# A two-block transformer kernel: the order of the opening transfers, of the first norm, and the memory of six modulation chunks

## The chip, the cores and the metric

The kernel is one program on one core of one Trainium2 chip. The metric is the device time of the whole program in microseconds (us), from one execution to the next within about a microsecond here. "Before" is the kernel as it stands, "the changed kernel" the one with the diff below.

## The reference

Two blocks work on a stream `x` of 256 tokens and a context stream `ctx` of 256 tokens, both 1,024 features wide. Only the very start of the first block is touched by the change. Cut to that:

```
sc, scc = silu(c), silu(c_ctx)
mod  = (sc  @ ada_w[0] + ada_b[0]) -> 9 sections of 1024     # for x
modc = (scc @ ada_w[0] + ada_b[0]) -> 9 sections of 1024     # for ctx
n  = rms_norm(h) * (1 + mod[1]) + mod[0]                     # h = x, and the same with modc for ctx
h  = h + 0.5 * mod[2] * (silu(n @ Wg) * (n @ Wu)) @ W_out    # first feed-forward, D_FF = 2816
... the mixer, a second feed-forward, a second layer, a second block
```

## The kernel before, in words

**Layout.** Features lie on the 128 partitions, so `h` is a tile of 8 feature tiles (k = 0 to 7) by 512 tokens (256 of `x`, 256 of `ctx`). Weights stream from memory in chunks of 128 x 2048 numbers (1 MB). Every large product is made from three products of rounded parts: `n` is split into `n_hi` and `n_lo`, a weight chunk into `w_hi` (ScalarE, a copy, `split_hi`) and `w_lo` (the chunk less `w_hi`, on VectorE in `split_lo`, or on GpSimd in `split_lo_pool`). TensorE then adds `w_hi*n_hi`, `w_hi*n_lo` and `w_lo*n_hi` into a bank.

**Who sets the order.** A `Plan` is written once by `compose`: a list of steps. Each of the five engine programs then walks the list and issues its own part of each step, in order, with waits on semaphores. So the order in which Python code adds steps is the order in which every engine issues them; nothing is reordered later. SyncE issues all DMAs on one queue, in the order of the list. There are 4 raw buffers (`raw0` to `raw3`); a load into one waits until the chunk that was in it has been split or multiplied.

**The opening.** `begin` loads the constants (`matrices`), the small vectors (`vectors`), and `h` (`tokens`, 2 MB in one transfer). ScalarE squares the 8 feature tiles; TensorE sums each square over the partitions (`sum_square`, 32 output columns). `rstd_steps` turns the sums into 1/rms: ScalarE copies the sums (`rstd_sums`), TensorE transposes and adds them (`rstd`), ScalarE takes a root, VectorE a reciprocal, TensorE spreads the result over a bank (`rstd_wide`).

**Modulation.** The scale (section 1) and shift (section 0) of the first norm are 8 chunks of `ada`, a chunk for two feature tiles each. For a chunk TensorE multiplies it with silu(c) (`mod_rows`, 8 matmuls), ScalarE copies the row, TensorE turns it into a column (`mod_turn`), VectorE adds its parts and the bias. Only then can VectorE scale the feature tiles (`norm_scale`), ScalarE make `n_hi`, VectorE make `n_lo` (`norm_split`).

**The first products.** `first_inward` multiplies two chunks of `ffn_in` (chunk 0 and chunk 1) with `n`, feature tile by feature tile, while the norm goes on in pairs of feature tiles, q = 0 to 3. For one feature tile that is 12 matmuls (2 chunks, 2 halves, 3 parts). `first_ffn` sets the order: scale and shift of pair q+1 are made on TensorE ahead of the products of pair q. After the four pairs the feed-forward goes on in a steady pattern (`hidden`): one chunk of `ada` for later sections (8 matmuls) and one chunk of `ffn_in` (48 matmuls), again and again.

Tiles `a_hi` and `a_lo` hold the feed-forward's hidden features, and are first written after the first products.

## Time and profile before

| what | value |
|---|---|
| device time, median of 3 runs | 2586.79 us (2586.43 to 2587.62) |
| the profiled execution's own time | 2589.93 us |
| its span | 2588.1 us |
| TensorE busy | 2441.9 us, 94% of the span |
| VectorE, ScalarE, GpSimd busy | 1150.8, 972.4, 227.4 us |

"Busy" is the time in which an engine had an instruction at work. The profile also has a chain of work that ended last, a time line of every engine and DMA queue, and tables of busy time by stretch with the clock that TensorE was granted, as a share of 2.4 GHz.

### The profile page before, as it was taken

How to read it: one execution, taken by the hardware profiler on the slowest of the kernel's cores; microseconds unless marked ns; L12 is line 12 of the kernel's file. 1: busy time of each engine (PE TensorE's matmuls, PEld its weight loads, DVE VectorE, ACT ScalarE, POOL GpSimd, SP SyncE). 2: the span in 40 equal slices, each digit the busy share in tenths (PEclk: the TensorE clock that was granted, in tenths of full speed). 3: DMA queues.
4: the chain of work that ended last, by engine and by line, in shares of the span. 5: the costliest groups of instructions: out<-in, count | busy, mean ns of one | idle time of the engine just before them, and what ended most of it. 6: DMA issues, size and time to landing. Idle time of an engine off the chain costs nothing.

```text
span 2588.1 us, 35270 instructions
## 1 busy us (share of the span) xinstructions
PE 2441.9 (94%) x14874; PEld 1991.0 (77%) x14874; DVE 1150.8 (44%) x1938; ACT 972.4 (38%) x1513; POOL 227.4 (9%) x82
## 2 busy tenths in 40 slices
PE   7999999999889999999999999989999977988997
PEld 4777777887667778877777887569997865767997
DVE  3322333345654333334233334845554566633664
ACT  4222223344333222223222323654444644644543
POOL 0000000001000000000000002120002463123000
PEclk8999999999989999999999999989998998989999
DMA  7445443214433443223445332124652201113452
GB/s 274 176 168 202 175 163 110 98 66 171 146 123 146 163 176 114 78 88 147 163 170 212 126 109 85 56 82 143 208 171 86 76 26 34 66 50 114 162 195 84
DMA packets 53070, 336.61 MB, mean 130 GB/s; under 512 B 5680, under 2 KB 7728, under 8 KB 21040
## 3 DMA queue, kind: packets, MB, share of 16 engines
q1 hardware_dynamic: 52912, 334.35, 36.3%
q8 instruction: 118, 1.93, 0.3%
q14 instruction: 40, 0.33, 0.0%
HBM read 333.28 MB, written 1.05 MB: 129 GB/s over the span
## 4 chain that ended last, share of the span: by engine, by line
PE 85%; DVE 8%; ACT 4%; issue 3%; DMA 0%; DVEq 0%; SPq 0%; POOL 0%; ACTq 0%
PE bank L1482 83%; PE bank L1491 2%; DVE temp L2000 1%; DVE column L2273 1%; ACT w_hi L1813 1%; DVE w_lo L2012 0%; DMA h<-tokens 0%; DVE l_q L2264 0%; DVE h L2000 0%; DVE temp L2260 0%; DVE y_lo L2054 0%; DVE h L2313 0%; ACT temp L1945 0%; DVE temp L2289 0%; DVE e_short L2231 0%
## 5 line engine op out<-in xcount | busy, mean ns | idle before, releaser
L1482 PE MATMUL bank<-n_hi,w_hi 128*128 128x512 f32 (+1 forms) x2312 | 819.4, 354 | 30.4 <-DVE w_lo L2012 11.3
L1482 PE MATMUL bank<-n_lo,w_hi 128*128 128x512 f32 (+1 forms) x2312 | 808.8, 350 | 0.0
L1482 PE MATMUL bank<-n_hi,w_lo 128*128 128x512 f32 (+1 forms) x2312 | 808.6, 350 | 0.0
L2012 DVE TENSOR_TENSOR w_lo<-raw,w_hi 128x2048 fp32r<-128x2048 f32 (+3 forms) x205 | 411.5, 2010 | 659.6 <-ACT w_hi L1813 659.6
L1813 ACT ACTIVATE w_hi<-raw 128x2048 fp32r<-128x2048 f32 (+3 forms) x251 | 419.9, 1675 | 574.1 <-DMA raw<-ffn_in 254.5
L1482 PEld LDWEIGHTS bank<-n_hi,w_hi 128*128 128x128 f32 x2312 | 444.4, 192 | 93.9 <-issue 22.2
L1482 PEld LDWEIGHTS bank<-n_hi,w_lo 128*128 128x128 f32 x2312 | 444.1, 192 | 56.5
L1482 PEld LDWEIGHTS bank<-n_lo,w_hi 128*128 128x128 f32 x2312 | 444.7, 192 | 52.7
L2440 POOL TENSOR_TENSOR w_lo<-raw,w_hi 128x2048 fp32r<-128x2048 f32 (+2 forms) x46 | 179.8, 3912 | 2101.6 <-ACT w_hi L1813 2101.6
L1482 PE MATMUL bank<-a_hi,w_hi 128*128 128x512 f32 (+1 forms) x880 | 308.2, 350 | 0.0
L1482 PE MATMUL bank<-a_hi,w_lo 128*128 128x512 f32 (+1 forms) x880 | 305.3, 347 | 0.0
L1482 PE MATMUL bank<-a_lo,w_hi 128*128 128x512 f32 (+1 forms) x880 | 305.1, 347 | 0.0
L1482 PEld LDWEIGHTS bank<-a_hi,w_hi 128*128 128x128 f32 x880 | 166.7, 189 | 26.5 <-issue 6.7
L1482 PEld LDWEIGHTS bank<-a_hi,w_lo 128*128 128x128 f32 x880 | 166.7, 189 | 21.2
L1482 PEld LDWEIGHTS bank<-a_lo,w_hi 128*128 128x128 f32 x880 | 166.8, 190 | 19.9
L1856 ACT ACTIVATE a_hi<-temp 128x512 fp32r<-128x512 f32 (+1 forms) x110 | 60.1, 546 | 300.4 <-DVE temp L2049 276.0
L2049 DVE TENSOR_TENSOR temp<-temp,bank 128x512 f32<-128x512 f32 (+1 forms) x88 | 54.4, 618 | 182.0 <-PE bank L1482 177.1
L1482 PE MATMUL bank<-raw,silu_c 128*32 128x256 f32 x1536 | 105.3, 394 | 6.4 <-DMA raw<-ada 3.4
L2000 DVE SCALAR_TENSOR_TENSOR h<-bank,mod,h 128x256 f32<-128x256 f32 x152 | 66.0, 478 | 79.0 <-PE bank L1482 78.9
L1491 PEld LDWEIGHTS bank<-matrices,temp 128*128 128x128 f32 (+1 forms) x456 | 49.0, 143 | 67.4 <-issue 36.1
L2054 DVE TENSOR_TENSOR a_lo<-temp,a_hi 128x512 fp32r<-128x512 f32 (+1 forms) x110 | 64.5, 586 | 75.0 <-ACT a_hi L1856 75.0
L1491 PE MATMUL bank<-matrices,temp 128*128 128x128 f32 (+1 forms) x456 | 81.7, 293 | 16.2 <-DVE temp L2289 8.4
(334 smaller groups left out, 2402.7 us busy)
## 6 DMA issues: line engine op xcount, KB each, us to landing
raw<-ffn_in SPq DMA_DIRECT2D x88, 1024.0 KB, 6.9
raw<-ada SPq DMA_DIRECT2D x72, 1024.0 KB, 4.9
raw<-ffn_out SPq DMA_DIRECT2D x32, 768.0 KB, 5.2
raw<-mod SPq DMA_DIRECT2D x24, 1024.0 KB, 4.9
raw<-up SPq DMA_DIRECT2D x22, 1024.0 KB, 4.8
raw<-ffn_out SPq DMA_DIRECT2D x32, 640.0 KB, 4.3
raw<-even_in SPq DMA_DIRECT2D x12, 1024.0 KB, 4.9
raw<-mix_out SPq DMA_DIRECT2D x8, 1024.0 KB, 4.8
```

What stands on the lines that cost most here:

```text
L1482: return pe.e.matmul(out, lhs, rhs, start=start, stop=stop, skip_group_check=True)
L1491: return pe.e.transpose(out, x, ident[0:x.shape[0], 0:x.shape[0]])
L1813: run(out, raw, ACT.Copy).then_inc(*up("w_hi", i))
L1856: run(hi, t, ACT.Copy).then_inc(*up("part_hi", id))
L2000: return stt_(out=out, in0=a, scalar=scalar, in1=b, op0=op0, op1=op1)
L2012: tt_(out, raw, hi.bitcast(F32), ALU.subtract).then_inc(*up("w_lo", i))
L2049: tt_(t, t, u, ALU.mult).then_inc(*up("gated", id))
L2054: tt_(lo, t, hi.bitcast(F32), ALU.subtract).then_inc(*up("part_lo", id))
L2273: dve.e.tensor_reduce(top, bank[:, :], AX.X, ALU.max).then_inc(*up("soft_max"))
L2440: tt_(out, raw, hi.bitcast(F32), ALU.subtract).then_inc(*up("w_lo_pool", i))
```

## The change

1. The opening transfers are issued in another order: `vectors`, the first half of `tokens`, `matrices`, the second half, and then without any wait ten chunks of 1 MB.
2. Six of the eight chunks of scale and shift (pairs q = 0, 1, 2) get memory of their own, `first0` to `first5`, that lies where `a_hi` and `a_lo` lie. They no longer pass through the raw buffers, which are free for the two `ffn_in` chunks and the last pair. Both chunks of a pair count up one semaphore, `first0`, `first1` or `first2` by pair, and `mod_rows` waits for its last value, so for both. (The rows further down show tiles `first0` to `first5` and a semaphore by pair.)
3. The rows of pair 0 (`scale_rows(0)`) stand ahead of the last two sums of squares, its turning (`scale_shift(0)`) inside the making of 1/rms.
4. The split of chunk 0: `w_hi` stands behind the root on ScalarE, and `w_lo` is made by GpSimd. The split of chunk 1 stands behind the first pair of the norm.
5. For pairs 1 to 3, rows stand ahead of the products of one feature tile, and the turning behind them, between the two feature tiles (`group_steps` now stops after each one).

Core of the diff:

```diff
-        while self.loaded < len(self.order):
+        while self.order is not None and self.loaded < (self.load_limit or len(self.order)):
...
-            if k % 2 and k < ktiles - 1:
+            if k < ktiles - 1:
...
     def first_ffn(self, dest):
         n, per = TOK, D // 256
-        self.split_ahead = 1
+        rows = {}
+
+        def scale_rows(q):
+            for sec in (1, 0):
+                f = 2 * q + 1 - sec
+                if f < FIRST:
+                    i, landed, raw = ("first", f), (f"first{q}",), self.mem["first"][f][:, :]
+                else:
+                    i, landed, raw, _ = self.next_chunk("ada", sec * 4 + q, CHUNK, parts=False)
+                bank, bank_freed = self.banks.take()
+                row, row_freed = self.temps.take()
+                self.add("mod_rows", i=i, landed=landed, w=raw.rearrange("p (k n) -> p k n", k=KD), pair=0, bank=bank,
+                         bank_freed=bank_freed, row=row, row_freed=row_freed)
+                if f >= FIRST:
+                    self.done_with(i, ("mod_rows", i))
+                self.banks.give(bank, ("mod_row", i))
+                at = sec * KD + 2 * q
+                rows[q, sec] = (i, row, dest[:, at:at + 2, :], self.vec("ada_b", at, 2))
+
+        def scale_shift(q):
+            for sec in (1, 0):
+                self.side_open = rows[q, sec]
+                self.end_side()
+            self.add("section", view=dest[:, KD + 2 * q:KD + 2 * q + 2, :], op=ALU.add, value=1.0)
+
+        def load_first(q):
+            self.add("load_first", q=q, loads=[(self.mem["first"][2 * q + 1 - sec][:, :], self.dram["ada"][sec * 4 + q, :, :])
+                                               for sec in (1, 0)])
+
         ready, found = [], [{}, {}]
-        norm = self.norm_steps(self.mod_scale(dest, 1), self.mod_scale(dest, 0), n, ready, True)
         products = self.first_inward(("ffn_in", 0), n, ready, found)
+        load_first(0)
+        self.load_limit = 2
+        self.load_ahead()
+        for q in range(1, FIRST // 2):
+            load_first(q)
+        self.load_limit = None
+        self.load_ahead()
+        scale_rows(0)
+        while self.square_count < KD:
+            m = self.sum_square()
+        self.squares = []
+        roots = self.rstd_steps(self.square_bank, KD, n, D, m)
+        next(roots)
+        scale_shift(0)
+        inv = self.drain(roots)
+        self.split_ahead, self.low_on_pool = 0, True
+        self.prepare_ahead(0)
+        self.split_ahead, self.low_on_pool = 1, False
+        norm = self.norm_steps(self.mod_scale(dest, 1), self.mod_scale(dest, 0), n, ready, inv)
         next(norm)
-
-        def scale_shift(q):
-            self.side = [("ada", 0, sec, q, 0, dest, ("ada_b", 0)) for sec in (1, 0)]
-            self.finish_side()
-            self.add("section", view=dest[:, KD + 2 * q:KD + 2 * q + 2, :], op=ALU.add, value=1.0)
-
-        scale_shift(0)
+        self.prepare_ahead(0)
         next(products)
         for q in range(per):
-            next(norm, None)
+            if q:
+                next(norm, None)
             if q + 1 < per:
+                scale_rows(q + 1)
+                next(products)
                 scale_shift(q + 1)
+                next(products)
             else:
                 self.split_ahead = 4
                 self.prepare_ahead(len(self.asked) - 1)
-            next(products, None)
+                self.drain(products)
         self.drain(norm)
+        self.a_free = [("mod_rows", ("first", FIRST - 1))] * A_SLOTS
         self.modulation("ada", 0, 0, dest, ("ada_b", 0), [2, 3, 4, 5, 6, 7, 8])
         halved = []
-        self.h_ready = [("tokens",)] * KD
+        self.h_ready = [(f"tokens{k // 4}",) for k in range(KD)]
...
+        dma(mem["vectors"][:, :], dram["vectors"]).then_inc(*up("vectors", n=16))
+        dma(mem["h"][:, 0:4, :], dram["tokens"][:, 0:4, :]).then_inc(*up("tokens0", n=16))
         dma(mem["matrices"][:, :], dram["matrices"]).then_inc(*up("matrices", n=16))
-        dma(mem["vectors"][:, :], dram["vectors"]).then_inc(*up("vectors", n=16))
-        dma(mem["h"][:, :, :], dram["tokens"]).then_inc(*up("tokens", n=16))
+        dma(mem["h"][:, 4:8, :], dram["tokens"][:, 4:8, :]).then_inc(*up("tokens1", n=16))
+
+    def load_first(q, loads):
+        for out, src in loads:
+            dma(out, src).then_inc(*up(f"first{q}", n=16))
...
+    mem["first"] = [place(f"first{i}", [P, CHUNK], at=a_at + i * 4 * CHUNK) for i in range(FIRST)]
```

How the change moves rows, as the program lists them. First TensorE, from its first matmul that adds up the sixth square to the first product. `temp` tiles there hold squares or modulation rows, `raw0` and `raw1` (before) and `first0` to `first3` (changed) hold chunks of `ada`. Before:

```order
L1482 MATMUL bank0<-temp5_89,matrices_90 32x512
L1482 MATMUL bank0<-temp0_84,matrices_90 32x512
L1482 MATMUL bank0<-temp1_85,matrices_90 32x512
L1482 MATMUL bank1<-matrices_90,temp2_86 128x1 x4
L1482 MATMUL bank2<-matrices_90,column0_98 128x128 x4
L1482 MATMUL bank3<-raw0_68,silu_c_96 32x256 x8
L1482 MATMUL bank4<-raw1_69,silu_c_96 32x256 x8
L1491 MATMUL bank5<-matrices_90,temp3_87 128x128 x2
L1491 MATMUL bank6<-matrices_90,temp4_88 128x128 x2
L1482 MATMUL bank4<-raw0_68,silu_c_96 32x256 x8
L1482 MATMUL bank5<-raw1_69,silu_c_96 32x256 x8
```

and the same place of the changed kernel:

```order
L1533 MATMUL bank0<-temp5_95,matrices_96 32x512
L1533 MATMUL bank1<-first0_68,silu_c_102 32x256 x8
L1533 MATMUL bank2<-first1_69,silu_c_102 32x256 x8
L1533 MATMUL bank0<-temp0_90,matrices_96 32x512
L1533 MATMUL bank0<-temp1_91,matrices_96 32x512
L1542 MATMUL bank3<-matrices_96,temp2_92 128x128 x2
L1542 MATMUL bank4<-matrices_96,temp3_93 128x128 x2
L1533 MATMUL bank5<-matrices_96,temp4_94 128x1 x4
L1533 MATMUL bank6<-matrices_96,column0_104 128x128 x4
L1533 MATMUL bank3<-first2_70,silu_c_102 32x256 x8
L1533 MATMUL bank4<-first3_71,silu_c_102 32x256 x8
```

The rows of pair 0 moved ahead of the last two sums, their turning ahead of the two steps of 1/rms; the rows of pair 1 stay last before the products, and their turning moved behind the first products (out of this piece).

Then VectorE, from its first work on the opening to the first pair's `n_lo`. Before:

```order
L2028 RECIPROCAL column0_98<-column0_98 128x4
L2012 TENSOR_TENSOR w_lo0_75<-raw2_70,w_hi0_72 128x2048
L2017 TENSOR_REDUCE mod0_93<-bank5 128x4
L2019 TENSOR_TENSOR mod0_93<-mod0_93,vectors_91 128x4
L2017 TENSOR_REDUCE mod0_93<-bank6 128x4
L2019 TENSOR_TENSOR mod0_93<-mod0_93,vectors_91 128x4
L2023 TENSOR_SCALAR mod0_93<-mod0_93 128x4
L2012 TENSOR_TENSOR w_lo1_76<-raw3_71,w_hi1_73 128x2048
L2000 SCALAR_TENSOR_TENSOR temp5_89<-h_63,mod0_93,bank2 128x256 x2
L2000 SCALAR_TENSOR_TENSOR temp0_84<-h_63,mod0_93,bank2 128x256 x2
L2000 SCALAR_TENSOR_TENSOR n_lo_65<-temp5_89,mod0_93,n_hi_64 128x256 x2
L2000 SCALAR_TENSOR_TENSOR n_lo_65<-temp0_84,mod0_93,n_hi_64 128x256 x2
```

and the changed kernel:

```order
L2068 TENSOR_REDUCE mod0_99<-bank3 128x4
L2070 TENSOR_TENSOR mod0_99<-mod0_99,vectors_97 128x4
L2068 TENSOR_REDUCE mod0_99<-bank4 128x4
L2070 TENSOR_TENSOR mod0_99<-mod0_99,vectors_97 128x4
L2074 TENSOR_SCALAR mod0_99<-mod0_99 128x4
L2079 RECIPROCAL column0_104<-column0_104 128x4
L2051 SCALAR_TENSOR_TENSOR temp5_95<-h_63,mod0_99,bank6 128x256 x2
L2051 SCALAR_TENSOR_TENSOR temp0_90<-h_63,mod0_99,bank6 128x256 x2
L2051 SCALAR_TENSOR_TENSOR n_lo_65<-temp5_95,mod0_99,n_hi_64 128x256 x2
L2051 SCALAR_TENSOR_TENSOR n_lo_65<-temp0_90,mod0_99,n_hi_64 128x256 x2
L2063 TENSOR_TENSOR w_lo1_82<-raw1_75,w_hi1_79 128x2048
```

The `w_lo` of chunk 0 left VectorE, and that of chunk 1 moved from ahead of the norm's first pair to behind it.

Last ScalarE in the changed kernel, the same stretch, where before the two `w_hi` stood between and behind the two modulation rows, ahead of any `n_hi`:

```order
L1869 ACTIVATE temp2_92<-bank1 128x256
L1869 ACTIVATE temp3_93<-bank2 128x256
L1882 ACTIVATE temp4_94<-bank0 128x512
L1887 ACTIVATE column0_104<-bank5,eps_113 128x4
L1864 ACTIVATE w_hi0_78<-raw0_74 128x2048
L1892 ACTIVATE n_hi_64<-temp5_95,mod0_99 128x256 x2
L1892 ACTIVATE n_hi_64<-temp0_90,mod0_99 128x256 x2
L1864 ACTIVATE w_hi1_79<-raw1_75 128x2048
```

Chunk 0 is now split behind the root (`column0`), chunk 1 behind the `n_hi` of the first pair.

## Rows read from the trace of the kernel before

**Rows 1.** The page's chain that ended last, shares of the span by engine.

```profile
PE 85%; DVE 8%; ACT 4%; issue 3%; DMA 0%; DVEq 0%; SPq 0%; POOL 0%; ACTq 0%
```

**Rows 2.** Busy time by stretch; then TensorE's granted clock, DMA share, GB/s.

```profile
11.50:20.00 8.50, 6.42 (x27) 2.81 (x28) 0.18 (x1) 5.08 (x10) 0.00 (x0) 1.00 1.01 425
...
26.80:37.00 10.20, 7.13 (x42) 3.96 (x43) 9.45 (x24) 3.61 (x9) 0.00 (x0) 0.50 0.99 394
63.30:124.00 60.70, 60.70 (x327) 47.17 (x327) 20.82 (x25) 19.00 (x23) 0.00 (x0) 1.00 0.46 174
```

**Rows 3.** The chain that ended last, pieces of the opening (start, us, what).

```profile
12.22 5.00 PE bank L1482 x16
...
23.67 1.81 ACT w_hi L1813
...
25.50 2.29 DVE w_lo L2012
```

**Rows 4.** Time line of SyncE's queue: issues of two `ada` chunks and one of `ffn_in`.

```profile
2.12 1.13 SPq L1455 DMA_DIRECT2D raw<-ada  x2
3.29 0.44 SPq L1455 DMA_DIRECT2D raw<-ffn_in  x1
```

**Rows 5.** DMA issues from 3.2 to 3.7 us: size, median us to landing.

```profile
raw<-ada SPq DMA_DIRECT2D x1, 1024.0 KB, 13.8
raw<-ffn_in SPq DMA_DIRECT2D x1, 1024.0 KB, 15.6
```

**Rows 6.** Time line of TensorE, opening and one later norm.

```profile
28.15 1.93 PE L1482 MATMUL bank<-raw,silu_c 128*32 128x256 f32 x16 [1.91 <-DMA raw<-ada]
...
33.73 1.11 PE L1491 MATMUL bank<-matrices,temp 128*128 128x128 f32 x4 [0.21 <-ACT temp L1818]
34.50 0.77 PE L1482 MATMUL bank<-n_hi,w_hi 128*128 128x512 f32 x1
...
40.78 0.39 PE L1482 MATMUL bank<-n_lo,w_hi 128*128 128x512 f32 x1
41.01 0.39 PE L1482 MATMUL bank<-n_hi,w_lo 128*128 128x512 f32 x1
41.33 1.93 PE L1482 MATMUL bank<-raw,silu_c 128*32 128x256 f32 x32
...
51.47 1.01 PE L1491 MATMUL bank<-matrices,temp 128*128 128x128 f32 x4
52.23 0.47 PE L1482 MATMUL bank<-n_hi,w_hi 128*128 128x512 f32 x1
...
63.32 1.07 PE L1482 MATMUL bank<-raw,silu_c 128*32 128x256 f32 x16
...
443.98 1.45 PE L1482 MATMUL bank<-temp,matrices 128*32 128x512 f32 x4
```

**Rows 7.** Time line of ScalarE and VectorE in that later norm.

```profile
447.21 0.26 ACT L1836 ACTIVATE column<-bank,eps 128x4 f32<-128x4 f32 x1 [1.14 <-PE bank L1482]
...
449.00 1.66 DVE L2000 SCALAR_TENSOR_TENSOR temp<-h,mod,bank 128x256 f32<-128x256 f32 x4 [1.25 <-PE bank L1482]
449.91 1.71 ACT L1841 ACTIVATE n_hi<-temp,mod 128x256 fp32r<-128x256 f32 x4 [2.44 <-DVE temp L2000]
```

**Rows 8.** Time line of VectorE, `n_lo` of the last pair in the opening.

```profile
54.70 1.67 DVE L2000 SCALAR_TENSOR_TENSOR n_lo<-temp,mod,n_hi 128x256 fp32r<-128x256 f32 x4
```

**Rows 9.** Time line of GpSimd and VectorE, second layer's mixer.

```profile
1597.02 4.62 POOL L2440 TENSOR_TENSOR w_lo<-raw,w_hi 128x2048 fp32r<-128x2048 f32 x1 [3.19 <-ACT w_hi L1813]
1609.91 4.59 POOL L2440 TENSOR_TENSOR w_lo<-raw,w_hi 128x2048 fp32r<-128x2048 f32 x1 [8.28 <-ACT w_hi L1813]
...
1597.03 4.88 DVE L2264 TENSOR_TENSOR o_k<-temp 128x256 f32<-128x256 f32 x1
1613.63 0.42 DVE L2259 TENSOR_TENSOR temp<-bank,stage 128x256 f32<-128x256 f32 x1 [11.72 <-PE bank L1482]
```

More of the change, by code:

```diff
@@ L64 @@
 TEMPS = 6
+FIRST = 6
 VECTORS = {}
@@ L414, in norm, with norm_steps @@
         ready = []
-        self.drain(self.norm_steps(scale, shift, n, ready, False))
+        self.drain(self.norm_steps(scale, shift, n, ready))
         return ready
-    def norm_steps(self, scale, shift, n, ready, pairs):
+    def norm_steps(self, scale, shift, n, ready, found=None):
         h, n_hi, n_lo = self.mem["h"], self.mem["n_hi"], self.mem["n_lo"]
-        inv, m = self.h_rstd(n)
+        inv, m = found or self.h_rstd(n)
+        pairs = found is not None
         e = next(self.ids)
```

5 lines of the change are left out of this document (2 added, 3 removed).

## The prediction

> **What bounds the kernel now.** I read the chain that ended last first: 85% of the span is TensorE [rows 1]. The table by stretch says where it isn't: from 63.3 us on TensorE is busy without a gap at the full clock (60.70 of 60.70 us), but ahead of that it has holes [rows 2]. In the opening the chain goes through the sums of squares, then the splits of the two weight chunks on ScalarE and VectorE (1.81 and 2.29 us) [rows 3]. The first product starts at 34.50 and the products of the opening end at 63.32 [rows 6], 28.8 us later. The lists of the two kernels are the same from there on but for tile numbers, so the change is worth what it moves the end of the opening's products, and nothing else. TensorE at work all the time behind it passes such a shift on in full.
>
> **When the first chunks are there.** The fourth and fifth transfers before are the two `ada` chunks. The two issues run together from 2.12 to 3.25, the second from about 2.6, and it landed 13.8 us later, at 16.4; the first `ffn_in` chunk landed at 3.29 + 15.6 = 18.9 [rows 4, 5]. So transfers land in the order of issue, 2.5 us for each MB, which is the 425 GB/s of that stretch [rows 2]. The change puts the same five pieces (vectors, matrices, tokens, two chunks of `ada`) ahead of the landing of the second chunk, only in another order: it still lands at 16.4. Then `ffn_in` at 18.9 and 21.4, and two more MB at some 0.39 to 0.42 MB/us (394 and 425 GB/s, [rows 2]) until about 26.5 for the second chunk of pair 1. The other four land by 36.8; their rows are wanted from 38 on.
>
> **Pair 0, the sums, and 1/rms.** Before, TensorE ended the sums at 17.22 (12.22 + 5.00, [rows 3]). Now the last two sums stand behind the rows of pair 0, and these wait for both chunks: 16.4. Two chunks of rows are 2 x 1.93 = 3.86 us at half clock and 1.93 us together at full clock [rows 6]. Which? TensorE has run in pieces until then with a hole from about 14.2 to 16.4; before, in such a broken stretch (26.8 to 37.0, busy 7.13 of 10.20 us), the clock stood at 0.50 [rows 2]. I take half: 20.25. Two sums, 1.45 us [rows 6]: 21.7. In the later norm the sums end at 445.43, the root at 447.47, and the scaling starts at 449.00 [rows 6, 7], so 2.04 and 3.57 us behind the sums. The turning of pair 0 (0.76 us from 51.47 to 52.23, [rows 6]) stands between; ScalarE's copy of the sums covers all but some 0.2 of it. Root done at 21.7 + 2.04 + 0.2 = 23.95, scaling from 25.45.
>
> **The splits.** ScalarE makes `w_hi` of chunk 0 behind the root, 1.81 us [rows 3] and a little: 25.8. GpSimd makes `w_lo`, 4.6 us against VectorE's 2.29 [rows 3, 9]: 30.4. Meanwhile the norm of pair 0: `n_hi` starts 0.91 behind the scaling [rows 7], at 26.4, takes 1.71, and `w_hi` of chunk 1 follows until about 29.95. `n_lo` could start 0.7 behind `n_hi`, at 27.1. But here is the term that I think decides. `n_lo` reads two tiles of on-chip memory (`temp`, `n_hi`). A VectorE addition of two such tiles started at 1597.03, 0.01 us behind a `w_lo` on GpSimd, and took 4.88 us in place of about 0.42; it ended 0.27 us behind GpSimd's end. One with an operand in a bank ran 0.42 us beside GpSimd [rows 9]. So `n_lo` waits for GpSimd: the first of four ends at 30.7, the others 0.42 each (1.67 for four, [rows 8]), 31.1 for the first feature tile, 31.95 for the second. `w_lo` of chunk 1 is queued behind them on VectorE: 2.29, so 34.2. The first feature tile's products with chunk 0 start at 31.1 in place of 34.5, but those with chunk 1 wait until 34.2.
>
> The Trainium skill (GPSIMD Engine Reference, Specifications) says the same as a rule: GpSimd's interfaces to SBUF are shared with VectorE, with contention for VectorE instructions that have two SBUF inputs. By that rule the trace agrees, with its 4.88 us, and it speaks against putting `w_lo` of chunk 0 on GpSimd beside the norm: with it the forecast is the one below, without it the first rival's.
>
> **From there to the end of the products.** At full clock a product matmul starts each 0.23 us (40.78 to 41.01) [rows 6]; at half I count nearly twice that, 0.43. Six matmuls of chunk 1: 34.2 + 1.36 = 35.5. Still to come: 7 feature tiles x 12 x 0.227 = 19.1; three turnings x 0.76 = 2.3 (one more than before, since that of pair 1 stood ahead of the first product, at 33.73); the rows of pairs 2 and 3, 2 x 1.87 = 3.75. One new wait: the turning of pair 3 now has only one feature tile (2.7) behind it before its `n_lo` is wanted. Before, from turning (51.47) to the first `n_lo` parts (54.70 + 0.84 = 55.54) it took 4.07 [rows 6, 8]; the cover is 0.76 + 2.72 = 3.48, so 0.5 to 0.6 us of wait. For pairs 1 and 2 another pair's rows (1.9) stand in the cover, and it holds. Sum: 35.5 + 19.1 + 2.3 + 3.75 + 0.55 = 61.2, 2.1 us ahead of 63.32.
>
> **The clock.** Before, it was 0.50 until 37.0, 3.3 us behind the start of unbroken work at 33.73 [rows 2, 6]. Now TensorE has holes again before 34.2 (from the end of pair 1's rows, 28.5 to 30.4, until 31.1, and from 32.5 or 33.7 to 34.2). Bounds of what that costs behind 34.2: nothing, if the rows of pair 1 (unbroken from 26.5) have raised it and the holes don't lower it; 1.65 us, half of 3.3, if it takes as long as before. I take 1.1, nearer the second, since the busy share of this stretch is like that of 26.8 to 37.0. Gain: 2.1 - 1.1 = 1.0 us.
>
> The profiled execution took 2589.93 us (span 2588.1), the median of the timed ones is 2586.79; a shift of 1.0 us is the same for both: **2585.8 us**. The runs before spread over 1.2 us, so less than about 0.2% (5.2 us) can't be told from no change.
>
> **What costs nothing.** The squares of the first half of `h` start at about 7 in place of 11.45, but the sums then wait for 16.4. The third split (chunk 2 of `ffn_in`) is loaded behind `w_lo` of chunk 1, lands by about 42 and is wanted near 57. `a_hi` is first written near 60, the six chunks in its memory are read by 41. If the load were late, the first steady product would wait for it, us for us.
>
> **Rivals.**
> 1. *VectorE isn't held.* `n_lo` ends at 28.8, `w_lo` of chunk 1 at 29.95 + 2.3 = 32.25, and its products start 1.95 us sooner: gain 4.05 less 0 to 1.65 for the clock, 2583.5 in the middle. For it: the held row was an addition, `n_lo` is of another kind. Against: both read two SBUF tiles.
> 2. *Full clock already at 16.4.* The rows take 1.93 less, and all up to `w_lo` of chunk 1 follows, gain 2.1 + 1.9 = 4.0 at the best: 2582.8. With rival 1 too, 6 us: 2580.8. Against: the hole ahead of 16.4.
> 3. *The clock stays down, slower.* If the holes at 28.5 and 32.5 keep it at 0.50 until the second feature tile is done, chunk 1's six matmuls take 2.6 (36.8), turning 1.0, twelve matmuls 5.1 (42.9); the rest at full clock is 22.1: 65.0, a loss of 1.7 us, 2588.5. It decides from a clock at 0.50 beyond 39 us on.
> 4. *Transfers share instead of queueing, slower.* Up to 14 are issued at once, where 7 were. If the later ones took bandwidth from the first, each us by which pair 0 lands behind 16.4 is lost in full: it eats the gain of 1.0 first, so from 6.2 us late, a landing at 22.6, the kernel is slower by 0.2%. With half of the bandwidth for the second chunks' 5 MB, which then land near 16.4 + 8, it is 2586.8 - 1.0 + 8 = 2594. Against: the transfers before landed in order, 2.5 us apart [rows 4, 5], with seven under way.
>
> **How the numbers follow.** My forecast (held, clock in between, 2584.7 to 2587) 0.56; rival 1 0.15; rival 2 alone 0.10, with rival 1 0.04; rival 3 0.10; rival 4 0.05. The range runs from the far side of rival 2 (2582.0) to rival 3 (2588.6) and leaves out the two rarest. Faster by over 0.2% (under 2581.6) needs rivals 1 and 2 together, or a gain that I don't see: 0.08. Slower by over 0.2% is rival 4: 0.06. The rest, 0.86, is no change that can be told.
>
> **What would show it.** Pair 0's rows start at 16.4 and not at 13.9. GpSimd's `w_lo` from 25.8 to 30.4, and the first `n_lo` over 3 us long, ending with it. TensorE waits for `w_lo` of chunk 1 near 34. A wait of some 0.5 us before feature tile 6. First steady rows at 62.3 in place of 63.32. I am wrong if the first `n_lo` takes 0.5 us, if the clock differs in these stretches, or if anything behind 63 us moves.

## The result and the profile after

| what | before | changed kernel |
|---|---|---|
| device time, median | 2587.47 us (20 runs, 2581.75 to 2592.03) | 2579.68 us (20 runs, 2578.12 to 2584.71) |
| ratio, 95% interval | | 0.9972 (0.9965 to 0.9978) |
| the profiled execution, its span | 2589.93, 2588.1 us | 2584.71, 2582.9 us |

The kernel became faster by 7.3 us (0.28%), and the time lies 2.3 us below the range of the forecast. The forecast said no difference that can be told, with a gain of 1.0 us. Runs of one kernel spread over some 6 to 10 us here, and not within about one as the text ahead of the prediction has it, so a single profile tells little of a total. The profiled execution of the changed kernel (2584.71 us) is the slowest of its 20. Where a number of the total is used below it is a median of 7 or more runs. A difference in us between the totals of whole kernels is taken from the ratio to runs of the kernel before on the same chip; one execution of that kernel, at 7566.63 us, was slow and is not counted.

The page of the changed kernel, the chain that ended last (it answers to [rows 1]):

```profile
PE 85%; DVE 8%; ACT 3%; issue 3%; DMA 0%; SPq 0%; DVEq 0%; POOL 0%; ACTq 0%
```

The table by stretch (the same columns as [rows 2]; the last stretch begins a little earlier, since the steady part does):

```profile
11.50:20.00 8.50, 6.54 (x40) 2.12 (x38) 0.00 (x0) 2.01 (x5) 0.00 (x0) 1.00 1.00 421
26.80:37.00 10.20, 7.46 (x49) 4.96 (x42) 8.10 (x13) 2.81 (x6) 2.68 (x1) 0.92 1.02 424
60.30:124.00 63.70, 63.70 (x352) 48.99 (x352) 23.08 (x27) 19.79 (x25) 0.00 (x0) 1.00 0.45 166
```

The first and last rows are as before: a full transfer queue at 421 GB/s, then TensorE without a gap. The middle row is not: the mean granted clock was 0.92 in place of 0.50, so TensorE was at 2.4 GHz in most of that stretch and not at 1.2.

The time line of SyncE's queue. All transfers of the opening are issued by 10.6 us:

```profile
2.60 1.15 SPq L1502 DMA_DIRECT2D first<-ada  x2
3.79 1.08 SPq L1506 DMA_DIRECT2D raw<-ffn_in  x2
4.91 1.99 SPq L1502 DMA_DIRECT2D first<-ada  x4
6.94 3.68 SPq L1506 DMA_DIRECT2D raw<-ada  x2
```

The chain that ended last begins with one transfer, which landed at 3.20 + 12.30 = 15.50:

```profile
3.20 12.30 DMA first<-ada
```

TensorE's time line, opening (it answers to [rows 6]):

```profile
15.64 3.64 PE L1533 MATMUL bank<-first,silu_c 128*32 128x256 f32 x32 [1.96 <-DMA first<-ada]
19.06 1.92 PE L1533 MATMUL bank<-temp,matrices 128*32 128x512 f32 x4
...
25.49 3.34 PE L1533 MATMUL bank<-first,silu_c 128*32 128x256 f32 x32 [0.94 <-DMA first<-ada]
30.30 0.47 PE L1533 MATMUL bank<-n_hi,w_hi 128*128 128x512 f32 x1 [1.47 <-DVE n_lo L2051]
...
33.21 0.50 PE L1533 MATMUL bank<-n_hi,w_hi 128*128 128x512 f32 x1 [1.27 <-DVE w_lo L2063]
...
53.67 0.39 PE L1533 MATMUL bank<-n_hi,w_lo 128*128 128x512 f32 x1
54.53 0.50 PE L1533 MATMUL bank<-n_hi,w_hi 128*128 128x512 f32 x1 [0.47 <-DVE n_lo L2051]
...
60.22 1.07 PE L1533 MATMUL bank<-raw,silu_c 128*32 128x256 f32 x16
```

GpSimd's time line, then VectorE's. VectorE's four `n_lo` took 4.79 us here, against 1.67 in [rows 8]:

```profile
24.94 4.54 POOL L2491 TENSOR_TENSOR w_lo<-raw,w_hi 128x2048 fp32r<-128x2048 f32 x1 [24.50 <-ACT w_hi L1864]
```

```profile
24.59 1.66 DVE L2051 SCALAR_TENSOR_TENSOR temp<-h,mod,bank 128x256 f32<-128x256 f32 x4 [1.25 <-PE bank L1533]
26.16 4.79 DVE L2051 SCALAR_TENSOR_TENSOR n_lo<-temp,mod,n_hi 128x256 fp32r<-128x256 f32 x4
30.88 2.28 DVE L2063 TENSOR_TENSOR w_lo<-raw,w_hi 128x2048 fp32r<-128x2048 f32 x1
```

The steady rows start at 60.22 in place of 63.32 [rows 6], 3.1 us earlier. That is all that the opening gives in the profiled pair, and the spans differ by 5.2. So two questions are open: why 3.1 and not 1.0, and where the rest comes from.

### The profile page after: what moved, and what is told of

It is laid out like the page before. It is cut to its first block, busy times and chain, and to the rows that moved or that the text cites. A ratio compares the mean times of both kernels' runs of the same rounds, so it can differ in the third digit from the quotient of the medians.

```text
span 2582.9 us, 35272 instructions
## 1 busy us (share of the span) xinstructions
PE 2441.5 (95%) x14874; PEld 1989.9 (77%) x14874; DVE 1151.1 (45%) x1937; ACT 972.1 (38%) x1513; POOL 231.9 (9%) x83
## 3 DMA queue, kind: packets, MB, share of 16 engines
q8 instruction: 118, 1.93, 0.3%
## 4 chain that ended last, share of the span: by engine, by line
PE 85%; DVE 8%; ACT 3%; issue 3%; DMA 0%; SPq 0%; DVEq 0%; POOL 0%; ACTq 0%
PE bank L1533 83%; PE bank L1542 2%; DVE temp L2051 1%; DVE column L2324 1%; ACT w_hi L1864 1%; DVE w_lo L2063 0%; DMA first<-ada 0%; DVE l_q L2315 0%; DVE h L2051 0%; DVE n_lo L2051 0%; DVE temp L2311 0%; DVE h L2364 0%; ACT temp L1996 0%; DVE y_lo L2105 0%; DVE temp L2340 0%
## 5 line engine op out<-in xcount | busy, mean ns | idle before, releaser
L2063 DVE TENSOR_TENSOR w_lo<-raw,w_hi 128x2048 fp32r<-128x2048 f32 (+2 forms) x204 | 409.1, 2008 | 653.7 <-ACT w_hi L1864 653.7
L1533 PE MATMUL bank<-raw,silu_c 128*32 128x256 f32 x1440 | 96.8, 387 | 3.0 <-DVE small L2277 2.0
```

The source lines that it names most:

```text
L1533: return pe.e.matmul(out, lhs, rhs, start=start, stop=stop, skip_group_check=True)
L2063: tt_(out, raw, hi.bitcast(F32), ALU.subtract).then_inc(*up("w_lo", i))
```

## Experiments

All were timed in five rounds beside the kernel before. Times in brackets are the lowest and the highest run, and ratios in brackets the 95% interval. The cuts of code show the core of each edit.

### The two kernels once more

No edit. 

> The kernel before, unchanged, profiled once more. Theory A (the 7.8 us of the medians are all won in the opening, whose length varies by the clock from run to run): the products of the opening end at a time that differs from 63.3 by a microsecond or more, and the stages behind them take the same time as in the first profile to within 0.5 us. Theory B (the clock of later broken stages, around 620 to 800 and 2280 to 2320 us, differs from run to run): the end of the opening's products is near 63.3 again, but the landmarks behind 620 us move by 2 to 4 us against the first profile of the same kernel.

Measured: 2587.58 us (2584.94 to 2593.59, 11 runs), ratio 1.0003 (0.9994 to 1.0011). The span of its profile was 4.9 us shorter than the first one's (2583.2 us). The opening ended 1.7 us earlier, and the rest was gained later, so neither theory holds alone.

> The changed kernel, unchanged, profiled once more. Its first profile is 2584.71 us where the median is 2579.7. Theory A: the end of the opening's products moves from 60.2 towards 56 to 57. Theory B: the opening stays within 1 us of 60.2, and the 3.8 us that were lost between 640 and 704 us against the kernel before are not lost again.

Measured: 2580.43 us (2578.32 to 2586.45, 7 runs), ratio 0.9974 (0.9963 to 0.9985), span 2581.9. The gain is real and repeats. The opening ended at 60.52, as theory B has it. Between the two profiles of the kernel before, the opening's end moved too (63.32 and 61.62 us), with some 14 and 10 us at half clock ahead of it. Over all profiles of this study with the opening of before (seven, two of them of cut kernels) it ended at 61.62 to 64.01, 62.9 in the mean; with that of the changed kernel (six, two of them cut) at 58.82 to 60.52, 59.8 in the mean. So 3.1 us is not the luck of one pair.

### The parts of the change by themselves

The new transfers and the new memory, with the compute order of before:

```diff
+        load_first(0) ... load_first(2)      # as in the change
+        inv = self.h_rstd(n)                 # sums and 1/rms first, as before
+        scale_rows(0)
...                                           # both splits on VectorE, as before
```

> The new transfers and the new memory with the order of the computation of before (all sums, 1/rms, then rows, turning, both splits on VectorE ahead of the norm; rows and turning together ahead of two feature tiles). Theory A (early landing of pair 1 is what counts): rows of pair 0 from about 17.6, first product near 30 and no wait for chunk 1, end of the opening's products near 59, so at least as fast as the changed kernel: 2579 to 2582. Rival (the order of the computation is what counts): first product near 34, 2585 to 2588.

Measured: 2586.41 us (2581.74 to 2592.48, 11 runs), ratio 0.9995 (0.9985 to 1.0005). The opening did what theory A has, the total what the rival has.

The new order, with the transfers and raw buffers of before:

```diff
-FIRST = 6
+FIRST = 0
...                                           # and the transfers of before
```

> The new order of the computation, GpSimd's split included, with the transfers of before (whole tokens, four raw buffers). Theory A: the rows of pair 1 wait until about 27 to 28 for raw buffers that are free only behind the rows of pair 0, the products with chunk 1 start near 34, end of the opening's products near 61.5, 2584 to 2586. Rival (the order is what counts): within 1 us of the changed kernel.

Measured: 2580.13 us (2577.35 to 2586.79, 7 runs), ratio 0.9969 (0.9957 to 0.9982). The order alone, GpSimd's `w_lo` included, gives all of the gain, so the rival holds. Yet in the profiles the opening ended at 58.38 us with the order alone and at 57.63 with the transfers alone, both earlier than with the whole change (60.22). So an earlier end of the opening doesn't by itself make a faster kernel. How far that holds for the typical run of the transfers alone isn't shown: its profiled execution (2581.91 us) was the second fastest of its 11.

### The same four, cut behind the first feed-forward

```diff
         self.first_ffn(mods[0])
         self.finish_side()
-        scales(mods[0], [4, 7], [8])
-        ...                                  # everything up to the store
```

> The kernel before, cut behind the first feed-forward (it leaves out the mixer, all later feed-forwards, the second layer and the second block, and stores h). Its time is the opening, some 380 us of steady work and the store. It is the base for the next three. Both theories: about 445 to 450 us. Theory A (what the full kernels differ by is made in the opening, most of it by the clock): its single times spread over 5 us or more, like the full kernel's. Theory B (it is made in later broken stages): they lie within 2 us.

> The changed kernel, cut in the same way. Theory A: 7 to 8 us under the cut kernel before. Theory B: 3 to 4 us under it, the shift of the end of the opening in the two first profiles (3.1 us), and the rest of the full kernel's gain comes behind 445 us.

> New transfers with the order of before, cut in the same way. Theory A: 1 to 2 us under the cut kernel before, as in the full kernel (1.4), because its opening spends longer at half clock in most runs than in the one profiled. Theory B: 5 to 6 us under it, as its profile's opening (5.7), and the full kernel gives it back later.

> New order with the transfers of before, cut in the same way. Theory A: 7 to 8 us under the cut kernel before. Theory B: about 5 us under it, as its profile's opening (4.9).

Measured: 451.19 us (450.63 to 451.36, 4 runs) for before, 446.55 (446.46 to 447.58, 4) for the changed kernel, 445.02 (444.87 to 450.12, 4) for the transfers alone, 446.15 (445.64 to 446.75, 5) for the order alone. Against before: -4.6, -6.2, -5.0 us, so theory B holds. The mean granted clocks were .983, .986, .991 and between .986 and .992 in most of the runs; .003 of 450 us is 1.4 us. So the opening's 3.1 us and a little less time at half clock would give the 4.6 (an estimate). Some 3 us of the changed kernel's gain then arise behind the first feed-forward, where the transfers alone lose 5. That last number is the less sure one: one of the four cut runs of the transfers alone took 450.12 us at a clock of .980, so part of its loss may lie in the opening of some runs.

### Is it the banks?

The changed kernel takes its accumulator banks in another order from the start, so all later tiles lie in other banks. Before with the banks renumbered to those of the changed kernel, and the reverse:

```diff
+    mem["banks"] = [mem["banks"][i] for i in (1, 2, 6, 0, 3, 4, 5, 7)]   # before
+    mem["banks"] = [mem["banks"][i] for i in (3, 0, 1, 4, 5, 6, 2, 7)]   # changed kernel
```

> The kernel before with nothing changed but which of the eight physical PSUM banks stands for which in its list (1, 2, 6, 0, 3, 4, 5, 7 in place of 0 to 7), so that behind the opening every step uses the bank that the changed kernel uses. Theory C (the full kernel's gain beyond the opening's 4.6 us comes from the banks that the later stages use): 2584 to 2585.5, some 2.5 to 3 us faster than the kernel before, and in the stretch from 2189 to 2361 us of the first profile 2.8 us or more are gone. Rival D (it comes from the shift alone, by how later holes fall against the clock): as before, within 1 us of 2587.6.

> The changed kernel with its banks renamed so that behind the opening every step uses the bank that it used before. Theory C: 2582.5 to 2583.5, only the opening's gain (4.6 us). Rival D: as the changed kernel, 2579.7 to 2580.4.

Measured: 2586.81 us (2584.42 to 2589.98, 11 runs), ratio 0.9997 (0.9988 to 1.0007), and 2580.04 us (2578.30 to 2583.24, 7 runs), ratio 0.9973 (0.9962 to 0.9983). The banks make no difference that can be told, as rival D has it.

### Is VectorE held by GpSimd, and what is it worth?

`n_lo` of the first pair reads its second tile from a bank and not from on-chip memory (this kernel leaves out the `n_hi` of those `n_lo`, so its result differs from the reference):

```diff
-            m = stt(lo, t, shift, hi.bitcast(F32), ALU.add, ALU.subtract)
+            m = stt(lo, t, shift, other[i] if other else hi.bitcast(F32), ALU.add, ALU.subtract)
```

> The changed kernel, but the two n_lo of the first pair take the bank with 1/rms as their second operand in place of n_hi (their values are not those of the reference; nothing else is left out). Same instruction, same count, one operand in PSUM. Theory (VectorE is held while GpSimd works because the instruction reads two SBUF tiles): the four n_lo take 1.7 us in place of 4.79, they end near 28, w_lo of chunk 1 near 31.3 in place of 33.2, and the products with chunk 1 start 1.9 us sooner; the total 1 to 2 us below the changed kernel. Rival (any VectorE work is held by GpSimd, or the wait is for something else): no change.

Measured: 2579.36 us (2577.45 to 2585.81, 8 runs), ratio 0.9974 (0.9964 to 0.9985). GpSimd's and VectorE's time lines of this kernel:

```profile
24.02 4.56 POOL L2492 TENSOR_TENSOR w_lo<-raw,w_hi 128x2048 fp32r<-128x2048 f32 x1 [23.58 <-ACT w_hi L1865]
```

```profile
25.68 1.65 DVE L2052 SCALAR_TENSOR_TENSOR n_lo<-temp,mod,bank 128x256 fp32r<-128x256 f32 x4
28.55 2.29 DVE L2064 TENSOR_TENSOR w_lo<-raw,w_hi 128x2048 fp32r<-128x2048 f32 x1 [1.22 <-ACT w_hi L1865]
```

Four `n_lo` took 1.65 us in the middle of GpSimd's 4.56, where they take 4.79 with both inputs in on-chip memory. The hold is shown, and that its condition is the second input. The Trainium skill (GPSIMD Engine Reference, Specifications) has contention for VectorE instructions with two SBUF inputs. By that rule, the trace agrees, and in the changed kernel the hold lasted to the end of the GpSimd instruction: the first of the four `n_lo` ended at 29.76, GpSimd at 29.48. The steady rows started at 57.91, 2.3 us earlier than in the changed kernel. Of these .9 us were there before the hold, since GpSimd began at 24.02 and not at 24.94. Two other profiles of the changed opening in which GpSimd began at 24.05 and 24.10 had the steady rows at 59.32 and 59.35, so the hold costs 1.4 us. The total shows nothing of it that can be told.

The other way round the hold: `w_lo` of chunk 0 is made by VectorE, behind `n_lo`:

```diff
-        self.split_ahead, self.low_on_pool = 0, True
+        self.split_ahead, self.low_later = 0, True
```

> The changed kernel with w_lo of chunk 0 on VectorE behind the n_lo of the first pair, in place of GpSimd. Theory: n_lo ends near 27.8, w_lo of chunk 0 near 30.1, of chunk 1 near 32.4 in place of 33.2; the total 0.5 to 1 us below the changed kernel. Rival (the split of chunk 0 is then the later one and the clock eats it): no change within 0.5 us.

Measured: 2583.28 us (2581.50 to 2586.79, 11 runs), ratio 0.9984 (0.9976 to 0.9993). VectorE's time line:

```profile
25.61 1.67 DVE L2051 SCALAR_TENSOR_TENSOR n_lo<-temp,mod,n_hi 128x256 fp32r<-128x256 f32 x4
27.20 4.49 DVE L2063 TENSOR_TENSOR w_lo<-raw,w_hi 128x2048 fp32r<-128x2048 f32 x2
```

Chunk 1's first product came at 31.74 in place of 33.21 and the steady rows at 58.79, so the opening is better than the changed kernel's, and by the ratio the total is 3 us worse. Again the total goes its own way.

### Where the rest arises

The same two kernels cut further on, behind the second feed-forward of the first layer:

```diff
         self.finish_side()
-        scales(mods[1], [1, 4, 7], [2, 8])
-        ...                                  # everything up to the store
```

> The kernel before, ended behind the second feed-forward of the first layer (near 1170 us), so its output leaves out all that follows. It is the partner of the same cut of the changed kernel; its time by itself is read only for its clock. Expected about 1172 us, at a mean granted clock of .97 to .98.

> The changed kernel, ended at the same place (all that follows is left out). Cut behind the first feed-forward, the change gave 4.6 us; whole, it gives 7.5. Theory E (the missing 3 us come in the broken stages of the mixer and of the later norm, where it depends on the clock's state when they begin): most of the 3 us lie at 640 to 800 and near 1160 us, so this cut is 6.5 to 8 us below its partner. Rival (the missing time comes late, at 2180 to 2320 us, where profiles of kernels with the new order lost 2.8 to 4.2 us less than the others): this cut is 4 to 5 us below its partner.

Measured: 1170.68 us (1169.68 to 1175.49, 5 runs) and 1167.65 us (1165.12 to 1168.20, 4 runs): -3.0, give or take some 3 us (an estimate from the spread of nine runs). Theory E's 6.5 to 8 us aren't there. At 1170 us the difference is no larger than at 450, so most of the missing time seems to arise later.

### GpSimd, or time itself?

Before, with only `w_lo` of chunk 0 on GpSimd:

```diff
+            pool, self.first_split = self.low_on_pool or self.first_split, False
-            self.add("split_lo_pool" if self.low_on_pool else "split_lo", ...
+            self.add("split_lo_pool" if pool else "split_lo", ...
```

> The kernel before with one part of the change alone: w_lo of the first feed-forward chunk is made by GpSimd and not by VectorE; all else as before, same result. Every kernel measured near 2580 so far uses GpSimd in the opening, and the four near 2583 to 2587 don't. Rival G (early use of GpSimd itself is what pays, by whatever way): the total falls by 3 us or more, to 2582 to 2584. Theory E (it pays only through what it does to the opening's order): w_lo lands 2.3 us later beside an n_lo that then is held, the first product is 1 to 3 us later than before, and the total is 2587.5 to 2590.5, not under 2586.

Measured: 2587.62 us (2584.17 to 2591.78, 11 runs) beside 2589.57 for before on that chip, ratio 0.9996 (0.9988 to 1.0005). The opening ended 2.0 us later (65.31), as expected, but the total didn't rise. Theory G's 3 us are not there. The median lies in theory E's range, but before was slower on that chip, and beside it no loss is seen.

Before, with 16 matmuls more behind the opening:

```diff
-        for k in range(KD):
+        for k in list(range(KD)) * (2 if 10 <= len(mod_count) < 12 else 1):
```

> The kernel before, in which two chunks of modulation rows in the steady stretch behind the opening (the 10th and 11th) are multiplied twice over, so that everything behind 100 us stands 1.94 us later (16 matmuls at .12 us) and nothing else changes; same result. If only the sum of work counts, the total is 1.9 us above before, 2589.0 to 2590.0. Theory E (where the later broken stages fall in time moves their cost): the shift in the total differs from 1.9 by over 1.5 us in either direction.

Measured: 2590.99 us (2588.29 to 2592.82, 11 runs), ratio 1.0007 (0.9998 to 1.0016), so +1.9 us of work gave +1.8 us (-0.5 to +4.1). A plain sum of work describes it. The interval is too wide to exclude theory E.

### One VectorE instruction

The trace of the kernel before with GpSimd's `w_lo` pointed elsewhere. Laid over that of the kernel before, row by row from the end, its VectorE rows of the last mixer first differ at one place. (Two rows near 1808 and 1813 us differ too, by .35 us less idle time and then .35 more, so nothing is left of that.) VectorE's time line of before, and of the changed kernel, at that place:

```profile
2180.68 0.47 DVE L2000 SCALAR_TENSOR_TENSOR temp<-s_y,vectors,bank 128x256 f32<-128x256 f32 x1
2181.71 0.42 DVE L2054 TENSOR_TENSOR y_lo<-temp,y_hi 128x256 fp32r<-128x256 f32 x1 [0.55 <-ACT y_hi L1856]
```

```profile
2178.87 0.47 DVE L2051 SCALAR_TENSOR_TENSOR temp<-s_y,vectors,bank 128x256 f32<-128x256 f32 x1
2180.24 0.42 DVE L2105 TENSOR_TENSOR y_lo<-temp,y_hi 128x256 fp32r<-128x256 f32 x1 [0.90 <-ACT y_hi L1907]
```

The same `y_lo`, behind the same `temp`, with the same releaser, starts .35 us later: idle .90 in place of .55. All profiles fall in two groups by this row. With .90: the changed kernel (two), the order alone, its banks renumbered, the plain second input, and before with GpSimd's `w_lo`. With .55: before (two), its banks renumbered, with two rows more, the transfers alone, and the low part late. The first group's VectorE program is one instruction shorter, since `w_lo` of chunk 0 is on GpSimd (1937 instructions on the page against 1938). Theory L is that this count decides, and nothing of what the change is about. Two kernels change the count (the first also shifts a few small tiles in memory):

```diff
-        dve.e.memset(mem["silu_c"][:, :, :, :], 0.0)         # before: two tiles side by side,
-        dve.e.memset(mem["zeros"][:, :], 0.0)                # one memset
+        dve.e.memset(mem["silu_c_zeros"][:, :], 0.0)
```

```diff
-        dve.e.memset(mem["zeros"][:, :], 0.0)                # changed kernel: two memsets
+        dve.e.memset(mem["zeros"][:, 0:4], 0.0)
+        dve.e.memset(mem["zeros"][:, 4:8], 0.0)
```

> The kernel before with one VectorE instruction fewer at its start, and nothing else: the two tiles that are zeroed lie side by side and are zeroed by one instruction and not by two. Same result. In the profiles so far every kernel whose VectorE program is one instruction shorter (the changed one, its order alone, and the kernel before with GpSimd's w_lo) starts one and the same small VectorE row of the last mixer .35 us later than the others do, and from there on the granted clock falls and rises at other moments. Theory L (the number of VectorE instructions ahead decides this, whatever made it smaller): the .35 us appear here too, the stretch from 2182 to 2361 us is over 2 us shorter than in the kernel before, and the median is 2 to 4 us lower, 2583 to 2586. Theory E (it comes from the moved opening): no .35 us, and a median within 1 us of the kernel before.

> The changed kernel with one VectorE instruction more at its start, in idle time: a small tile is zeroed by two instructions instead of one. Same result. Theory L: the .35 us near 2180 are gone, the stretch from 2182 to 2361 us takes as long as in the kernel before, and the median is 2 to 4 us above the changed kernel, 2582 to 2584, so that what is left of the gain is about the 4.6 us of the opening. Theory E: no difference from the changed kernel by over 1 us, 2579 to 2581.

The row in the first (before, one less), then in the second (changed kernel, one more):

```profile
2179.54 0.42 DVE L2053 TENSOR_TENSOR y_lo<-temp,y_hi 128x256 fp32r<-128x256 f32 x1 [0.90 <-ACT y_hi L1856]
```

```profile
2175.55 0.42 DVE L2106 TENSOR_TENSOR y_lo<-temp,y_hi 128x256 fp32r<-128x256 f32 x1 [0.55 <-ACT y_hi L1907]
```

The .35 us go with the count, in both directions. What lies behind it is read from two rows of ScalarE, the roots of two norms on either side of this stretch. Before:

```profile
2165.83 0.26 ACT L1836 ACTIVATE column<-bank,eps 128x2 f32<-128x2 f32 x1
2361.42 0.26 ACT L1836 ACTIVATE column<-bank,eps 128x2 f32<-128x2 f32 x1 [0.70 <-PE bank L1482]
```

The changed kernel:

```profile
2164.01 0.26 ACT L1887 ACTIVATE column<-bank,eps 128x2 f32<-128x2 f32 x1
2355.71 0.26 ACT L1887 ACTIVATE column<-bank,eps 128x2 f32<-128x2 f32 x1 [0.70 <-PE bank L1533]
```

Before with one less:

```profile
2163.31 0.26 ACT L1836 ACTIVATE column<-bank,eps 128x2 f32<-128x2 f32 x1
2355.03 0.26 ACT L1836 ACTIVATE column<-bank,eps 128x2 f32<-128x2 f32 x1 [0.70 <-PE bank L1482]
```

The changed kernel with one more:

```profile
2159.68 0.26 ACT L1887 ACTIVATE column<-bank,eps 128x2 f32<-128x2 f32 x1
2354.33 0.26 ACT L1887 ACTIVATE column<-bank,eps 128x2 f32<-128x2 f32 x1 [0.70 <-PE bank L1533]
```

The stretch between them took 195.59 us before, 191.70 in the changed kernel, 191.72 in before with one less, and 194.65 in the changed kernel with one more. Most of the difference is clock. The 60 us ahead of the second root in the tables by stretch (columns as in [rows 2]), for before, the changed kernel, one less and one more:

```profile
2295.00:2355.00 60.00, 55.00 (x433) 51.14 (x432) 5.00 (x17) 27.87 (x41) 32.29 (x7) 0.91 0.32 107
```

```profile
2293.20:2353.20 60.00, 55.32 (x464) 52.24 (x462) 5.00 (x17) 27.53 (x41) 36.20 (x8) 0.97 0.35 124
```

```profile
2292.50:2352.50 60.00, 55.32 (x464) 52.23 (x462) 5.00 (x17) 27.55 (x41) 36.18 (x8) 0.97 0.35 124
```

```profile
2288.80:2348.80 60.00, 55.32 (x435) 52.61 (x435) 5.00 (x17) 26.35 (x37) 33.13 (x8) 0.89 0.33 110
```

A granted clock of .91 in 60 us is some 11 us at half clock (60 x .09 x 2), .89 is some 13, and .97 is some 3.5. Between the roots the clock's records have 20.5 us at half before, 13.6 in the changed kernel and in one less, and 23.9 in one more. (In one more a ScalarE row just ahead of the root came .6 us earlier too, so that kernel differs from before by more than the .35 us.) Over all 14 profiles of whole kernels, the stretch between the two roots was 2.4 to 3.9 us shorter than in before where the row's idle time was .90 (seven), and 0 to .9 us shorter where it was .55 (seven).

That is not yet a gain of the whole, for behind the second root some of it is lost again. The two roots in the second profile of the changed kernel:

```profile
2159.57 0.26 ACT L1887 ACTIVATE column<-bank,eps 128x2 f32<-128x2 f32 x1
2352.72 0.26 ACT L1887 ACTIVATE column<-bank,eps 128x2 f32<-128x2 f32 x1 [0.70 <-PE bank L1533]
```

| profile | first root at | between the roots | second root to the end of the span |
|---|---|---|---|
| before | 2165.8 | 195.6 | 226.7 |
| before again | 2160.9 | 195.6 | 226.7 |
| changed kernel | 2164.0 | 191.7 | 227.2 |
| changed kernel again | 2159.6 | 193.2 | 229.2 |
| before with one less | 2163.3 | 191.7 | 227.2 |
| changed kernel with one more | 2159.7 | 194.7 | 226.7 |

In all seven profiles with .90 the last part is .5 to 2.5 us longer than in before. From the first root to the end three of the seven are 3.4 us shorter, one is 1.3, and three (the changed kernel again, the order alone, and before with GpSimd's `w_lo`) are not shorter at all. So in the first pair the 5.2 us are 3.1 of the opening, 1.3 of it lost up to the first root, 3.9 gained between the roots and .5 lost behind them. In the second pair the spans differ by 1.3 us, all of it ahead of the first root, though the medians differ by over 7.

The totals: before with one less 2584.00 us (2580.91 to 2593.00, 11 runs), the changed kernel with one more 2583.40 us (2578.78 to 2588.12, 12 runs), beside 2584.64 for before on that chip (which was 3 us faster than the chips of the other runs, so the ratios count). Ratios: 0.9993 (0.9982 to 1.0004) and 0.9991 (0.9980 to 1.0001). In the changed kernel one idle instruction more goes with a ratio of 0.9991 where it was 0.9972, which would be 4.9 us of its 7.3. The two intervals don't meet, but that of the second measurement of the changed kernel (up to 0.9985) overlaps it. It was another chip too, and the changed kernel as it is wasn't timed on that one: that it gains less there is a rival that no run excludes. With one less the total of before is 1.8 us lower by the ratio, with an interval of -4.7 to +1.0. So both directions are as expected, and neither shows how much of the total the count is worth.

## Why the prediction was wrong

**The step that failed** is the one in its first part: "the change is worth what it moves the end of the opening's products, and nothing else". The lists of instructions are the same behind the opening, as it says, but VectorE's list is one instruction shorter ahead of them. In the profiled pair the same list between the two roots near 2165 and 2360 us took 191.70 us in place of 195.59, more than the opening's 3.1. The totals differ by 7.3 us where the cut behind the first feed-forward gives 4.6. With the count put back the changed kernel is 0.09% faster than before (a gain of 0 to 5 us), on another chip. The sentence behind it, that TensorE's steady work passes a shift on in full, was read from a row that ends at 124 us [rows 2]; over the whole span the mean granted clock was .971, which is some 150 us at half clock (2588 x .029 x 2), most of it further on. The shift didn't come through that unchanged: the opening ended 5.7, 4.5 and 2.3 us earlier than its neighbour's in three profiles (the transfers alone and the low part late against before, the plain second input against the changed kernel), and by the ratios the totals gained 1.3 and 4.1 us, and nothing in the third. Had the step held, the opening's 3.1 us would have given 2583.7, inside the range.

**Pair 0 lands.** Forecast 16.4, measured 15.50. The sum took the landing of the second `ada` chunk in [rows 5] over and said that another order of the same pieces changes nothing. The .9 us lie ahead of the last part of `tokens`; behind it the two chunks of `ada` took 5.0 us in both kernels. The landing of `tokens` in before (start and us, so at 11.43), then the second half of it in the changed kernel (issued at 2.12, us to landing last, so at 10.5):

```profile
1.65 9.78 DMA h<-tokens
```

```profile
h<-tokens SPq DMA_DIRECT2D x1, 1024.0 KB, 8.4
```

How much of it is the order isn't settled. In the ten profiles with the transfers of before the second chunk landed at 15.44 to 16.68, 16.2 in the mean; in the ten with the new ones at 15.25 to 16.46, 15.6 in the mean. So a forecast from one profile was open by 1.2 us here, and part of the .9 may be chance.

**From there to the first products.** The rows took 3.64 us (forecast 3.86), the two sums ended at 21.0 (21.7), scaling began at 24.59 (25.45), GpSimd ran from 24.94 to 29.48 (25.8 to 30.4), the first product came at 30.30 (31.1) and chunk 1's at 33.21 (34.2). Each of these is the forecast less the .9 of the landing, to .2 us. One thing in it looks odd: the forecast took half clock for the rows, and their time is that of half clock, but the granted clock of this stretch reads 1.00. The same 32 matmuls of another pair, in unbroken work at 1.00, took 1.93 us. The table of that stretch, and the later row:

```profile
15.70:19.20 3.50, 3.50 (x34) 1.80 (x36) 0.00 (x0) 0.38 (x1) 0.00 (x0) 1.00 1.02 428
```

```profile
37.98 1.93 PE L1533 MATMUL bank<-first,silu_c 128*32 128x256 f32 x32
```

The same rows and the same stretch in the profile of the changed kernel with its banks renumbered:

```profile
15.62 3.62 PE L1533 MATMUL bank<-first,silu_c 128*32 128x256 f32 x32 [2.59 <-DMA first<-ada]
```

```profile
15.70:19.20 3.50, 3.50 (x34) 2.03 (x35) 0.00 (x0) 0.38 (x1) 0.00 (x0) 0.52 1.02 426
```

There the record reads 0.52, and the rows took as long. So the clock was most likely at half in both, and the record of the first profile missed it. Ahead of the slow ones TensorE had been idle for 1.96 us, waiting for the transfer. With the transfers alone the rows of pair 0 came behind other work without a hole, and took 1.93 us.

**VectorE is held.** Forecast: `n_lo` over 3 us long, ending with GpSimd. It took 4.79 for four, and the experiment with a bank as second input takes it away. This step was right, from one row of another stage [rows 9]; rival 1 falls. Its price was 1.4 us of the opening (59.32 and 59.35 against 57.91), less than the 1.95 given there.

**The new wait** before feature tile 6 was there: 0.86 us from 53.67 to 54.53 between two starts that lie .23 apart elsewhere, so .6, as forecast.

**The clock in the opening** was the other term that was mis-sized. The sum put 1.1 us on products at half clock behind 34.2. There were none in this profile: the granted clock was back at 28.4, and from 33.21 to 60.22 it took 27.0 us, which is the forecast's 28.1 less this term. The near bound of the range that the text gave ("nothing, if the rows of pair 1 have raised it") was the case, in this profile. In five later profiles of this opening or nearly this one it rose at 29.3 to 34.2, in four of them ahead of chunk 1's products. In this pair the opening gave 3.1 in place of 1.0: .9 to 1.0 for the landing, 1.1 for the clock.

**Rivals 3 and 4** fell: no later half clock, no transfer later for the others. Rival 2 fell too: whatever the record of the clock says, pair 0's rows took 3.64 us, so the 1.9 us of that rival weren't there to be had. "Faster by over 0.2%" had 0.08, most of it for rivals 1 and 2 together; it came about by neither.

**What stays open.** Why one instruction less starts a later one .35 us later: the trace shows the idle time and the same releaser. That VectorE's program is loaded in pieces, with a seam that falls elsewhere, would fit, and the records of the DMA packets have a hint. A packet of 8 KB in the queue that the page calls "q14 instruction" starts between .27 us ahead of this row and .01 behind its start in all seven profiles with .55, and .67 to .95 behind it in all seven with .90. That the queue serves VectorE, and that it is the cause, isn't shown. Also open are why the transfers alone keep 1.3 of some 6 us, which the count doesn't explain, and where the typical run of the changed kernel has its 7.3 us: the profiled pairs show 5.2 and 1.3 of it, and every profile is one execution.

## What to carry to other kernels

Two kernels whose instruction lists agree from some point on aren't equal from there on: a shift, or one instruction more or less ahead, can change when later rows start, and in stretches where TensorE has holes that went with several us of clock here, some of it lost again further on. For a change worth under 0.3% ask of every stretch with holes behind it what clock it had, and give the range the spread of that. Before a small gain is put down to an idea, add or take away one idle instruction on each engine and time it again, beside the kernel without it on the same chip. Follow a gain in one stretch to the end of the span, and in more than one profile. A GpSimd operation beside VectorE is only cheap if VectorE's operations meanwhile have at most one input in on-chip memory, as the `n_lo` with a bank did here.

## What the runs showed of the hardware

- VectorE's `n_lo`, with two inputs in on-chip memory, stood still while GpSimd made a `w_lo`: 4.79 us for four in place of 1.67; with one input in a bank, 1.65.
- With one VectorE instruction less in the first microseconds a row near 2180 us started .35 us later (idle .55 and .90), in 7 of 7 profiles with 1937 instructions and none of 7 with 1938.
- Matmuls behind a hole of 1.96 us took twice their time (3.64 us for 32, against 1.93) while the granted clock read 1.00; in another profile they took 3.62 and it read 0.52. The record seems to have missed a stretch at half clock, so look at the durations too.
- The .35 us went with 13.6 or 17.1 us at half clock between the two roots in place of 20.5, and with .5 to 2.5 us more behind them.
- Runs of one kernel spread over some 5 to 12 us of 2587, and the mean granted clock over .968 to .975 before and .970 to .975 in the changed kernel; over 103 runs of the kernel before .001 of it goes with some 1.7 us.
- Which accumulator banks a kernel uses made no difference that can be told (0.9997 and, against 0.9972, 0.9973).
